# A joint gather of u and v in the expert layer of a transformer block, and weights laid out on the host

### What does this kernel compute?

```python
def peer_ffn(x, w_q, sub_keys, u, v):
    ...
    def chunk(xc):
        q = (xc @ w_q).reshape(PEER_CHUNK, PEER_HEADS, 2, PEER_DKEY // 2)
        s = jnp.einsum('chpk,hpnk->chpn', q, sub_keys).astype(f32)
        sv, si = lax.top_k(s, PEER_TOPK)
        cand = sv[:, :, 0, :, None] + sv[:, :, 1, None, :]
        cand_idx = si[:, :, 0, :, None] * PEER_NKEYS + si[:, :, 1, None, :]
        cv, ci = lax.top_k(cand.reshape(PEER_CHUNK, PEER_HEADS, PEER_TOPK * PEER_TOPK), PEER_TOPK)
        e = jnp.take_along_axis(cand_idx.reshape(PEER_CHUNK, PEER_HEADS, -1), ci, axis=-1)
        gate = jax.nn.softmax(cv, axis=-1)
        h = jax.nn.gelu(jnp.einsum('cd,chkd->chk', xc, u[e]).astype(f32))
        return jnp.einsum('chk,chkd->cd', (gate * h).astype(xc.dtype), v[e])

def reference(x, w_in, w_out, ...):
    ...
        h = rms_norm(x, norm_mix_g[l])
        proj = h @ w_in[l]
        ...                       # o_diff, o_nsa: the two attentions
        x = x + jnp.concatenate([o_diff, o_nsa], axis=-1) @ w_out[l]
        x = x + peer_ffn(rms_norm(x, norm_ffn_g[l]), peer_w_q[l], peer_sub_keys[l],
                         peer_u[l], peer_v[l])
    return rms_norm(x, final_norm_g)
```

### What does the change do?

`u` and `v` are laid side by side on the host, so that one indirect DMA brings 8 KB for each token (1 MB in all), and 512 gathers take the place of 1024. The two rings become one of 8 slots of 1 MB in the same memory; a slot is free when its `v` half has been used. The weights are formed for four ranks at a time, inside the unit, by VectorE (`weigh`) and ScalarE (`weights`), and the `v` rows are added four ranks behind the dot products. The sums of TensorE stay in PSUM over all units of a tile; `add_sum` runs once a tile, no longer once a unit. The input weights, the head's query weights and the sub-keys are laid out on the host as they lie on chip, and the transposes of sub-keys and of small constants are gone. Left out of the diff: declarations of semaphores, the waits of the start, and plain renames.

```diff
@@ -59,6 +59,7 @@
 RING = 8
 VD = TOPK // 4
 VP = TOPK - VD
+BATCH = 4
 GELU_C, GELU_S = 0.044715, 0.7978845608028654
...
@@ -199,12 +202,11 @@
         wo = {0: at(132, KD, D), 2: at(36, KD, D)}
         wo_chunk = [at(36, D), at(84, D), at(88, D)]
 
-        u_ring = at(100, RING, D)
-        v_ring = at(132, RING, D)
+        ring = at(100, RING, 2 * D)
         hx = [at(164, 1, D), at(168, 1, D), at(68, GT, D)]
         hxT = [at(172, KD, P), at(172, KD, P), at(172, KD, GT * P)]
         qT = at(180, 2, GT * P)
-        diag = at(182, VP, P)
+        diag = at(182, 2 * (BATCH - 1), P)
...
@@ -244,9 +246,11 @@
         grec = sb("grec", [P, 1])
         gate = sb("gate", [P, TOPK])
         hdot = sb("hdot", [P, 2, TOPK])
-        gel = sb("gel", [P, 4, TOPK])
-        th = sb("th", [P, TOPK])
-        wgt = sb("wgt", [P, 2, TOPK])
+        cube = sb("cube", [P, BATCH])
+        arg = sb("arg", [P, 2, BATCH])
+        gated = sb("gated", [P, 2, BATCH])
+        th = sb("th", [P, 2, BATCH])
+        wgt = sb("wgt", [P, 2, BATCH])
 
...
@@ -297,25 +300,16 @@
 
         x_d = A["x"][0].rearrange("(t p) d -> t p d", p=P)
         out_d = out[0].rearrange("(t p) d -> t p d", p=P)
-        w_in = A["w_in"][0].rearrange("(k p) n -> p k n", p=P)
         wo_d = A["w_out"][0].rearrange("(k p) n -> p k n", p=P)
-        wq_d = A["peer_w_q"][0].rearrange("(k p) n -> p k n", p=P)
-        sk_d = A["peer_sub_keys"][0].rearrange("h s n k -> h n s k")
-        u_d, v_d = A["peer_u"][0], A["peer_v"][0]
+        uv_d = A["peer_uv"]
...
+        pieces = [(name, sum(n for _, n in parts)) for name, parts in PIECES]
+        piece_at = [KD * sum(n for _, n in pieces[:q]) for q in range(len(pieces))]
...
@@ -450,6 +444,9 @@
         def dense_steps(g):
             return attention_steps(g) + POST[g]
 
+        def sum_banks(t):
+            return ps[4:6] if t == NT - 1 else ps[0:2]
+
...
@@ -508,8 +502,8 @@
                         load(pairT[kv][0:64, SEQ:2 * SEQ], pairT[kv][64:128, SEQ - 1:2 * SEQ - 1], s_pair)
                 if name == "vv":
                     sy.wait_ge(s_blk, 2)
-                for o, c, n in parts:
-                    load(piece_buf(q)[:, :, o:o + n], w_in[:, :, c:c + n], s_wb[q % 3])
+                load(piece_buf(q), A["w_in"][:, piece_at[q]:piece_at[q] + KD * n].rearrange("p (k n) -> p k n", k=KD),
+                     s_wb[q % 3])
                 if q == 6:
...
@@ -528,8 +522,8 @@
                     sy.wait_ge(s_bcopy, 16)
                     load(scr2, scr.rearrange("a l -> (a l)").partition_broadcast(P), s_bcopy)
             def load_head(k):
-                load(wq, wq_d[:, :, bass.ts(k % PH, 256)], s_wq)
-                load(sk_raw, sk_d[k % PH], s_wq)
+                load(wq, A["peer_w_q"][k % PH].rearrange("p (k n) -> p k n", k=KD), s_wq)
+                load(sk_T, A["peer_sub_keys"][k % PH].rearrange("p (a n) -> p a n", a=2), s_wq)
 
...
@@ -568,7 +562,7 @@
                             sy.wait_ge(s_wo_ps, 2 * GROUPS[1][0] + 2)
                     load_bias(k)
                 elif kind == HEAD:
-                    sy.wait_ge(s_qT_ps, k)
+                    sy.wait_ge(s_sc_ps, k if k <= GU else GU + 2 * (k - GU))
                     load_head(k)
...
@@ -602,58 +596,40 @@
             g.affine_select(out=row_ok[:, :], in_=row_ok[:, :], compare_op=ALU.is_ge, fill=0.0,
                             base=-(CMP_LEN - 1), pattern=[[0, 1]], channel_multiplier=1).then_inc(s_pool, 1)
 
-            def gather(ring, table, sems, slot, j):
-
-                g.indirect_dma_start(ring[:, j % RING, :], None, table,
-                                     bass.IndirectOffsetOnAxis(eidx[:, slot, j:j + 1], 0)).then_inc(sems[j % RING], 16)
-
             def turn():
 
                 g.sem_inc(s_turn, 1)
 
-            def u_gather(n, slot, j, full):
+            def gather(n, slot, j, full):
+
                 if full:
-                    g.wait_ge(s_dot, TOPK * n + (j - RING + 1))
-                    turn()
-                gather(u_ring, u_d, s_u, slot, j)
-
-            def v_gather(n, slot, j, full):
-                if full:
-
-                    before = j - RING
+                    freed = j - RING
                     if on_dve(j):
-                        g.wait_ge(s_vdv, VD * n + (before // 4 + 1))
-                    elif before >= 0:
-                        g.wait_ge(s_vmm, VP * n + (pe_rows(before) + 1))
+                        g.wait_ge(s_vdv, VD * n + (freed // BATCH + 1))
+                    elif freed >= 0:
+                        g.wait_ge(s_vmm, VP * n + (pe_rows(freed) + 1))
                     else:
                         g.wait_ge(s_vmm, VP * n + (pe_rows(j + RING) + 1 - VP))
                     turn()
-                gather(v_ring, v_d, s_v, slot, j)
+                g.indirect_dma_start(ring[:, j % RING, :], None, uv_d,
+                                     bass.IndirectOffsetOnAxis(eidx[:, slot, j:j + 1], 0)).then_inc(s_row[j % RING], 16)
 
             def unit(n, slot):
 
+                first = isinstance(n, int) and n == 0
+                if first:
+                    g.wait_ge(s_wo_ps, 2)
+                    turn()
                 g.wait_ge(s_prep, n + 1)
                 turn()
-                first = isinstance(n, int) and n == 0
-                second = isinstance(n, int) and n == 1
                 for j in range(TOPK):
-                    if first and j == 4:
-                        g.wait_ge(s_wo_ps, 2)
-                        turn()
-                    if first and j == RING:
-                        for ahead in range(RING):
-                            v_gather(0, 0, ahead, False)
-                    u_gather(n, slot, j, not first or j >= RING)
-                    if not first and not (second and j < RING):
-                        v_gather(n - 1, (slot - 1) % 4, j, not second or j >= RING)
+                    gather(n, slot, j, not first or j >= RING)
 
             for n in range(GU):
                 unit(n, n % 4)
             with g.Fori(GU // 4, NU // 4) as quad:
                 for s in range(4):
                     unit(quad * 4 + s, s)
-            for j in range(TOPK):
-                v_gather(NU - 1, (NU - 1) % 4, j, True)
 
         @block.scalar
         def _(act):
...
@@ -728,8 +704,6 @@
 
             def head(k, w):
 
-                act.wait_ge(s_skT_ps, k + 1)
-                copy(sk_T, ps[3][:, 256:512].rearrange("p (a n) -> p a n", a=2), 1.0).then_inc(s_skT, 1)
                 act.wait_ge(s_qT_ps, k + 1)
                 copy(qT[:, :, 0:w], ps[2][:, 0:2 * w].rearrange("p (a n) -> p a n", a=2), 1.0).then_inc(s_qT, 1)
 
@@ -813,17 +787,22 @@
                 step(0, s)
 
 
-            def weights(n, slot):
-
-                act.wait_ge(s_th_in, n + 1)
-                act.activation(th[:, :], gel[:, 2, :], ACT.Tanh, scale=GELU_S).then_inc(s_th, 1)
-                if not (isinstance(n, int) and n == 0):
-                    act.wait_ge(s_vmm, n * VP)
-                act.wait_ge(s_w, n + 1)
-                for j in range(TOPK):
-                    if not on_dve(j):
-                        act.activation(diag[:, pe_rows(j), :], ident, ACT.Copy,
-                                       scale=wgt[:, slot % 2, j:j + 1]).then_inc(s_dg, 1)
+            def weights(n, b):
+
+                act.wait_ge(s_th_in, n * 8 + (2 * b + 2))
+                act.activation(th[:, b % 2, :], arg[:, b % 2, :], ACT.Tanh, scale=GELU_S).then_inc(s_th, 1)
+                act.wait_ge(s_th, n * 4 + (b + 1))
+                for r in range(BATCH):
+                    one = gated[:, b % 2, r:r + 1]
+                    ins = act.activation(wgt[:, b % 2, r:r + 1], th[:, b % 2, r:r + 1], ACT.Identity, scale=one,
+                                         bias=one)
+                ins.then_inc(s_w, 1)
+                act.wait_ge(s_w, n * 4 + (b + 1))
+                if not (isinstance(n, int) and n == 0 and b < 2):
+                    act.wait_ge(s_vmm, n * VP + (BATCH - 1) * (b - 1))
+                for r in range(BATCH - 1):
+                    act.activation(diag[:, (b % 2) * (BATCH - 1) + r, :], ident, ACT.Copy,
+                                   scale=wgt[:, b % 2, r:r + 1]).then_inc(s_dg, 1)
 
             def unit(n, slot, k, w, dense, prep):
 
@@ -832,20 +811,22 @@
                         if w == P or slot % 2 == 0:
                             head(k, w)
                         scores(n + 2)
+                    if on_dve(j):
+                        weights(n, j // BATCH)
                     if dense and (n, j) in places:
                         step(*places[(n, j)])
+                    if isinstance(n, int) and n == 0 and j == 5:
+                        gate_exps(1, 1)
                     if dense and (n, j) == PREPARE_2:
                         gate_exps(2, 2)
                     if j == J_GATE and not (isinstance(n, int) and n in (0, 1, NU - 1)):
                         gate_exps(n + 1, (slot + 1) % 4)
```

(209 more changed lines are left out.)

35 lines of the change are left out of this document (10 added, 25 removed).

### What does the profiler show before the change?

The page is one execution under the profiler, slowest core; times in us unless marked ns, Lnnn a source line. Parts: engine busy times, 40 slices in busy tenths (PEclk is TensorE's granted clock), DMA queues, the critical chain, the costliest instruction groups (busy, mean ns, idle before and its releaser), DMA issues.

```text
span 1813.3 us, 17504 instructions
## 1 busy us (share of the span) xinstructions
PE 1396.6 (77%) x4249; PEld 730.4 (40%) x4249; DVE 1262.5 (70%) x3059; ACT 326.4 (18%) x980; POOL 1140.8 (63%) x1036
## 2 busy tenths in 40 slices
PE   6999964888778899999788676767676667776666
PEld 3466743544333455555444232323232323232222
DVE  1102329898678899998839778787877777877763
ACT  3002312131122223323202111111111111111002
POOL 0000016687767567777737777777777777777773
PEclk9999885998999889999989888888898889888788
DMA  8724029899999999999998999999999999999996
GB/s 255 183 72 148 1 88 385 295 375 380 405 404 405 365 346 384 399 396 379 394 344 323 384 372 390 377 388 373 407 388 371 388 377 387 407 374 371 356 371 260
DMA packets 215707, 610.42 MB, mean 337 GB/s; under 512 B 29024, under 2 KB 78345, under 8 KB 215478
## 3 DMA queue, kind: packets, MB, share of 16 engines
q0 software_dynamic: 147456, 536.94, 77.3%
q1 hardware_dynamic: 68150, 72.40, 12.2%
HBM read 606.61 MB, written 6.06 MB: 338 GB/s over the span
## 4 chain that ended last, share of the span: by engine, by line
PE 28%; DVE 25%; DMA 22%; issue 18%; POOL 6%; ACT 1%; DVEq 0%; POOLq 0%; SPq 0%; ACTq 0%
DMA arena<-in_peer_v,eidx 15%; PE bank L1144 10%; DVE arena L1489 7%; PE bank L894 6%; POOL arena L607 6%; DVE arena L1495 3%; DMA arena<-in_peer_u,eidx 3%; PE bank L997 3%; PE bank L892 2%; DMA arena<-in_w_out 2%; PE bank L1042 1%; DMA arena<-in_peer_sub_keys 1%; PE bank L946 1%; DVE arena L1276 1%; DVE arena L1333 1%
## 5 line engine op out<-in xcount | busy, mean ns | idle before, releaser
L1144 PE MATMUL bank<-arena 128*128 128x512 f32 x1536 | 840.0, 688 | 298.7 <-DMA arena<-in_peer_v,eidx 201.3
L607 POOL DMA_INDIRECT arena<-in_peer_u,eidx x512 | 561.4, 1097 | 445.1 <-DVE eidx L1391 262.7
L1489 DVE CUSTOM_DVE_ANT_0 arena<-arena 128x1024 f32<-128x1024 f32 x512 | 620.0, 1227 | 179.3 <-DMA arena<-in_peer_u,eidx 159.6
L607 POOL DMA_INDIRECT arena<-in_peer_v,eidx x512 | 577.9, 1129 | 209.4 <-issue 135.4
L1144 PEld LDWEIGHTS bank<-arena 128*128 128x128 f32 x1536 | 312.1, 218 | 722.7 <-issue 626.2
L661 ACT ACTIVATE arena<-bank 128x256 f32<-128x256 f32 (+6 forms) x198 | 83.6, 431 | 757.3 <-PE bank L1055 214.8
L1495 DVE SCALAR_TENSOR_TENSOR arena<-arena,wgt 128x1024 f32<-128x1024 f32 x128 | 164.4, 1284 | 18.9 <-DMA arena<-in_peer_v,eidx 17.5
L1042 PEld LDWEIGHTS bank<-arena 128*128 128x128 f32 x768 | 131.5, 221 | 51.4 <-issue 46.6
L1042 PE MATMUL bank<-arena 128*128 128x128 f32 (+1 forms) x768 | 150.0, 343 | 0.0
L825 ACT ACTIVATE arena<-arena,wgt 128x128 f32<-128x128 f32 x384 | 115.7, 387 | 21.9 <-DVE wgt L1515 21.9
L894 PE MATMUL bank<-arena 128*128 128x512 f32 x256 | 110.4, 593 | 1.1 <-ACT arena L683 1.1
(11 more groups left out here) (143 smaller groups left out, 947.1 us busy)
## 6 DMA issues: line engine op xcount, KB each, us to landing
arena<-in_peer_w_q SPq DMA_DIRECT2D x24, 1024.0 KB
arena<-in_w_out SPq DMA_DIRECT2D x2, 4096.0 KB, 25.9
arena<-in_peer_u,eidx POOLq DMA_INDIRECT x512, 7.2
arena<-in_peer_v,eidx POOLq DMA_INDIRECT x512, 7.1
arena<-in_w_in SPq DMA_DIRECT2D x7, 1024.0 KB, 5.4
arena<-in_w_out SPq DMA_DIRECT2D x8, 512.0 KB, 10.1
bias_copies<-bias_rows SPq DMA_DIRECT2D x1, 3840.0 KB
arena<-in_peer_sub_keys SPq DMA_DIRECT2D x24, 128.0 KB
```

The lines of the kernel that those rows point to most:

```text
L607: g.indirect_dma_start(ring[:, j % RING, :], None, table, bass.IndirectOffsetOnAxis(eidx[:, slot, j:j + 1], 0)).then_inc(sems[j % RING], 16)
L1144: ins = mm(ps[c][:, :], diag[:, pe_rows(j), :], v_ring[:, j % RING, c * 512:(c + 1) * 512], start=j == 0, stop=j == TOPK - 2)
L1489: v.tensor_tensor_reduce(r, r, hx_of(t), 1.0, 0.0, ALU.mult, ALU.add, hdot[:, slot % 2, j:j + 1]).then_inc(s_dot, 1)
```

### How fast was the old version?

| | |
|---|---|
| time, median of 3 runs | 1824.85 us (1823.04 to 1833.87) |
| profiled execution: its own time | 1815.08 us |
| profiled execution: span | 1813.3 us |
| busy share of the span: PE, PEld, DVE, ACT, POOL | 77%, 40%, 70%, 18%, 63% |
| mean granted TensorE clock | 0.886 |
| moved by DMA | 610.42 MB, mean 337 GB/s |
| first gather | GpSimd waits 262.7 us for the first list of experts |

### What was predicted before the run?

The DMA engines were taken as the limit from the first gathers on. Savings of 50, 17 and 5 us, 72 us at most, less 15 us of gaps left a gain of 57 us: 1768 us, range 1712 to 1832.

### Did it help?

New time over old: 1.0912, so slower.

The changed kernel takes 1991.98 us (median of 4 runs, 1983.79 to 2000.34) against 1823.94 us for the kernel before in the same comparison: a ratio of 1.0912, 95% interval 1.0869 to 1.0955. It is 9% slower, where 3% faster was forecast. The profiled execution has a span of 1998.6 us.

A forecast was written before the change was run, and what follows sets the result against it.

The forecast's parts named there:

- the DMA engines are the limit: From the first gathers to the end, DMA share 0.98 to 1.01 at 373 to 385 GB/s; PE and DVE mostly wait.
- joined rows save 50 us of packets: Gather queue: joined rows halve 147,456 packets, saving 73,728 at 11 ns each over 16 engines, 50 us.
- A straight line through the mean packets of two queues: Packet price from both DMA queues' mean packet sizes and times: 11 ns per packet beside 25.8 GB/s.
- packed weights save 17 us: Packed head weights and sub-keys take away about 24,000 small packets, saving 17 us.
- the start 5 us: Packed input weights help only the TensorE-bound start, and some waits for sub-keys go: 5 us.
- a slot's cycle takes 19 of 22 us, so 15 us of gaps: Eight-slot ring: holding and refilling a slot takes about 19 us of a 22 us cycle; 15 us of gaps taken.
- 5.4 us from the group's last rows to the first freed slot: In the slot's cycle: some 4 us for dots and weights, then 1.4 us for a row's two matmuls.
- The 5 us from a gather's issue until its rows flow: In the slot's cycle: the next gather needs some 5 us from issue to flow.
- The other side: Held slots leave the DMA idle for 7% of 1520 us, 106 us lost: 1859 us; slower by over 1%, chance 0.14.

The follow-up runs named there:

- the run with the lead given back: Changed kernel with v products at their own rank and no wait for the weights, which are left out of the output: 1739.15 us.

### Why was the prediction wrong?

**The outcome.** The kernel became 9.1% slower (1991.98 against 1823.94 us) because the single ring lost its lead. A rank is one gathered row of `u` and of `v` for every token of a tile; the ring has slots for eight ranks. Before, the gather into a slot could be issued when the engines had done the rank that used it, eight ranks ahead. After, the slot of rank j is held until the four rows of its group have landed and been weighed, and until TensorE reaches rank j + 4, where the `v` product of rank j stands in its order; the gather leaves four ranks ahead or fewer (six for the one row in four that VectorE adds), GpSimd issues in order, and the DMA queue runs dry. Its idle time rose from 187 to 422 us while its work fell from 1627 to 1577 us. The runs around the change, one timing each from the third row on, with the DMA's idle time (one less the sum of the queues' shares, times the span):

| `v` product stands | waits for the weights of | time us | DMA idle us |
|---|---|---|---|
| as before, two rings | 16 ranks, one unit back | 1823.94 | 187 |
| four ranks behind (the change) | four ranks | 1991.98 | 422 |
| three to one ranks behind | four ranks | 1945.42 | 363 |
| four ranks behind | nothing (weights left out) | 1919.09 | 380 |
| two ranks behind | two ranks | 1789.89 | 263 |
| at its own rank | nothing (weights left out) | 1739.15 | 229 |

Reading from the last row: the lag of four ranks costs 180 us with no wait for weights, and the wait for the group's weights 73 us on top. In the other order the sizes differ: with the weights kept, moving the products up from four ranks behind to three to one returned only 47 us, and leaving out the weights and the last ranks of lag then 206 us. Each of the two holds the slot while the other is taken away, so neither has a share of its own. Halving both, with all the computation done, gives 1790 us, below the kernel before, so the joined gather itself is no loss. That was also tried directly: the changed kernel with two 4 KB gathers in each slot took 2076.53 us, slower still, with 94 us more of work in the gather queue.

**Step: the DMA engines are the limit.** About right for the kernel before (share 0.98 to 1.01 from 500 us on), though a share near 1 did not mean that less work is less time: the packing alone took some 14 us of work out of the time after 265 us, and the kernel was no faster. Wrong for the kernel after, where it is 0.82 to 0.91. I carried the limit over to a kernel that had lost the queue depth which made it one.

**Step: joined rows save 50 us of packets.** The mechanism is right, the size was too small. The gather queue's work fell from 1402 us to 1310 us, 92 us less, in the run with the lead given back. In the changed kernel it was 1375 us, and with the same ring filled by two 4 KB gathers a slot 1469 us: again 94 us for the joined rows. Only 27 us of it show between the kernels before and after, as a joined packet took 298 ns in the changed kernel and 284 ns with the lead given back. A straight line through the mean packets of two queues was too coarse a price.

**Step: packed weights save 17 us, the start 5 us.** They saved nothing: with the packing alone the kernel took 1823.51 us against 1827.29 (0.9994, 0.9962 to 1.0025). The queue's work did fall by 27 us; about 13 of them lay in the first 265 us, which TensorE bounds, and the rest became idle time. The first gather started at 265.0 us before and at 263.9 us after, 1 us of the 5.

**Step: a slot's cycle takes 19 of 22 us, so 15 us of gaps.** This is the step that failed, by 235 us of added idle time against 15. The sum held each engine ready when its turn came, with 5.4 us from the group's last rows to the first freed slot. The trace shows 13.8 us in the attention stage, from the start of the group's last dot product at 785.04 to the gather into its first slot at 798.86. The dot product and the weights took 4.2 us of it, as forecast, but TensorE came to the `v` products only 5.0 us after that. They stand four ranks back in its order, behind attention matmuls that waited for an attention instruction of VectorE, which stands behind the next dot product: by this order a slot's release hangs on a row that lands after the group. Most of the loss falls in this stage: its last output projection ends 149 us later than before, and the rest of the kernel adds 36 us. Then the matmuls were priced too low. The forecast had 1.4 us for the two of a row, the time of two records of the profile, but a row leaves four: 840.0 us over 384 rows, 2.2 us a row, before. And TensorE, idle while it waits, came back at the 1.2 GHz level (granted clock 0.50), so that the matmuls of two `v` rows took 6.11 us where they took 3.70 us before. How much of the loss is the clock's was not separated from the wait that brings it on. The 5 us from a gather's issue until its rows flow were about right: the median from issue to landing is 8.4 us in the changed kernel, of which 2.8 us are the transfer by the forecast's rate. An average also misled: 3 us of slack in a mean cycle is no room for stages in which the steps of one rank differ by several us.

**The other side.** The strongest way to a slower kernel was named rightly, held slots that leave the DMA idle, but with 106 us of it and a chance of 0.14. The diff itself showed the four ranks of lag (`v_sum(n, slot, j - BATCH)`), and read as a lead that halves in the stage where VectorE was 88% busy, it should have carried the forecast.

### What carries over to other kernels?

When two buffers with separate lives are joined, count for each slot how many steps ahead its next load can be issued, in the order of instructions of every engine that must let go of it. The joined slot has the life of the longer one and waits for every step between. A saving on a queue comes through only while the queue stays full, and not always then. Where a group must be formed before a buffer is free, groups of two in eight slots left the DMA at a share of 0.92 to 0.99, groups of four at 0.82 to 0.91.

### What did the runs show of the hardware?

Gathers of 8 KB rows kept full move more than those of 4 KB rows: 414 GB/s from 1300 to 1700 us in the run with the lead given back, against 381 GB/s in the same stretch before, both at a DMA share of 1.00. The Trainium skill, "DMA: Bandwidth & Descriptors", section "Measured (HBM→SBUF, 128 partitions, SWDGE, issued from GpSimd)", has 425 GB/s for one transfer of 16 MB; a stream of 1 MB gathers came close to it here. The mean time of a gather packet depends on how the queue is fed, for the same bytes and packets. With 8 KB rows it was 298 ns in the changed kernel (68.8% of 1998.6 us x 16 / 73,728) and 284 ns with the lead given back. With 4 KB rows it was 159 ns in the ring that held its slots (70.8% of 2075.5 us x 16 / 147,456) and 152 ns in the kernel before. Either way one packet of the joined rows took 6 to 7% less than two of the single ones.
